# Two post-LayerNorms moved from row layout to feature-on-partition layout in a hybrid RWKV-7 / MLA encoder step

### What is the reference?

```
def _layernorm(x, g, b):
    mu = jnp.mean(x, -1, keepdims=True)
    var = jnp.mean(jnp.square(x - mu), -1, keepdims=True)
    return (x - mu) * lax.rsqrt(var + LN_EPS) * g + b

def _post(x, mix, ln1_g, ln1_b, w_up, w_down, ln2_g, ln2_b):      # mix = concat(rwkv, mla) @ w_out
    h = _layernorm(DEEPNORM_ALPHA * x + mix, ln1_g, ln1_b)
    f = jnp.einsum('blf,fd->bld', jnp.square(jax.nn.relu(jnp.einsum('bld,df->blf', h, w_up))), w_down)
    return _layernorm(DEEPNORM_ALPHA * h + f, ln2_g, ln2_b)
```

### What does the change do?

The two LayerNorms are computed with features on partitions. The residual rows come transposed: the prompt rows from a copy of the transposed bank in the prefix, the decode rows by eight element-wise DMAs at the head of the late stage. VectorE adds the residual straight from the two halves of the product's bank. The mean is a matmul with a matrix of 1/1024, ScalarE squares, VectorE adds four squares each, and a matmul with the same matrix adds the rest; the inverse root is computed on all 128 partitions. Gain and bias are per-partition scalars, one small load for all four rows of them. The output is stored transposed, and the host turns it.

```
+def transposed_rows(K):
+    return K["h"][:, :].rearrange("p (k n) -> p k n", k=KD)          # k_h is now [P, P + D]
 # prefix, turn_h
-                    copy(hT[0][:, ks, 0:rows_in(u)], bank[:, :, 0:rows_in(u)]).then_inc(S("h_hi"), 1)
+                    last = copy(hT[0][:, ks, 0:rows_in(u)], bank[:, :, 0:rows_in(u)])
+                    if u == OWN:
+                        last = copy(hT_own[:, ks, 0:P], bank[:, :, :])
+                    last.then_inc(S("h_hi"), 1)
 # SyncE, late stage, after the loop over loads() and ahead of the steps
+            if late:
+                for k in range(KD):
+                    sp.dma_start(transposed_rows(K)[:, k, P:MINE], io["h_sample"][:, P * k:P * k + P].rearrange("t p -> p t"),
+                                 allow_slow_non_contiguous=True)\
+                      .then_inc(out("h_sample"), 16)
 # SyncE, phase_mlp
-            sp.dma_start(h_s[:, :], io["h_sample"]).then_inc(S("rows_landed"), 16)
-            load_row("ln1_g")
-            load_row("ln1_b")
+            sp.dma_start(norms[:, :, :], io["norms"]).then_inc(S("norms_landed"), 16)
...
-            sp.dma_start(io["o_y"][0:P, :], h[:, :]).then_inc(io["stored"]("y"), 16)
-            sp.dma_start(io["o_y"][P:MINE, :], h_s[:, :]).then_inc(io["stored"]("y"), 16)
+            rows = io["o_y"].rearrange("(k p) n -> p k n", p=P)
+            for half in range(2):
+                ks = slice(4 * half, 4 * half + 4)
+                sp.wait_ge(S("y_on_vector"), half + 1)
+                sp.wait_ge(S("y_on_scalar"), half + 1)
+                sp.dma_start(rows[:, ks, :], back[:, ks, :]).then_inc(io["stored"]("y"), 16)
 # TensorE
                 for k in range(KD):
+                    if name == ("up", 0) and k % 4 == 0:
+                        pe.wait_ge(S("h1_lo"), k // 4 + 1)
                     last = product(...)
-            def turn_back(name, half):
...
+            def add_up(bank, x_, k):
+                return pe.matmul(bank[:, 0:MINE], mean_w[:, :], x_[:, k, :], start=k == 0, stop=k == KD - 1)
+            def spread_of_rows(bank, done):
+                for half in range(2):
+                    pe.wait_ge(S("partial"), 2 * done + half + 1)
+                    last = pe.matmul(bank[:, 0:MINE], mean_w[:, :], partial[half][:, :], start=half == 0, stop=half == 1)
+                last.then_inc(S("var_done"), 1)
             for q in range(N_OUT):
                 pe.wait_ge(S("w_lo"), q + 1)
-                for m in range(2):
-                    up(q, m, xT, ("out", 2 * q + m))
-                if q == N_OUT - 2:
-                    turn_back("out", 0)
-            turn_back("out", 1)
-            pe.wait_ge(S("h1_ready"), 2)
-            turn("h1", (h, h_s))
+                for m in range(2 * q, 2 * q + 2):
+                    up(q, m - 2 * q, xT, ("out", m))
+                    if m >= 2:
+                        J.wait_taken(pe, ("out", m - 2))
+                        add_up(banks[4], back, m - 2)
...
+            spread_of_rows(banks[5], 0)
 # ScalarE
-                    low_sum("out", m, back[:, m, :])
+            def squares(done):
+                for half in range(2):
+                    ks = slice(4 * half, 4 * half + 4)
+                    act.wait_ge(S("centred"), 2 * done + half + 1)
+                    act.activation(rowsT[:, ks, :], back[:, ks, :], ACT.Square).then_inc(S("squared"), 1)
+            for half in range(2):
+                act.wait_ge(S("scaled"), half + 1)
+                for k in range(4 * half, 4 * half + 4):
+                    last = act.activation(xT[:, k, 0, :], back[:, k, :], ACT.Identity, scale=norms[:, 0, k:k + 1], bias=norms[:, 1, k:k + 1])
+                last.then_inc(S("h1_hi"), 1)
 # VectorE
+            def residual(m, bank):
+                out = back[:, m, :]
+                step(dve.scalar_tensor_tensor(out, rowsT[:, m, :], ALPHA, bank[:, MINE:2 * MINE], ALU.mult, ALU.add))
+                return dve.tensor_tensor(out, out, bank[:, 0:MINE], ALU.add)
+            def centre(bank, done):
+                dve.wait_ge(S("mean_done"), done + 1)
+                for half in range(2):
+                    ks = slice(4 * half, 4 * half + 4)
+                    dve.tensor_tensor(back[:, ks, :], back[:, ks, :], wide_row(bank, half), ALU.subtract).then_inc(S("centred"), 1)
+                for half in range(2):
+                    dve.wait_ge(S("squared"), 2 * done + half + 1)
+                    dve.tensor_reduce(partial[half][:, :], rowsT[:, 4 * half:4 * half + 4, :].rearrange("p k n -> p n k"), X, ALU.add)\
+                       .then_inc(S("partial"), 1)
+            def root(bank, done):
+                dve.wait_ge(S("var_done"), done + 1)
+                step(dve.tensor_scalar(var, bank[:, 0:MINE], LN_EPS, None, ALU.add))
+                rsqrt(dve, step, rstd, var, root_t)
+            def scaled(half):
+                ks = slice(4 * half, 4 * half + 4)
+                dve.tensor_tensor(back[:, ks, :], back[:, ks, :], wide_row(rstd, half), ALU.mult).then_inc(S("scaled"), 1)
...
+            centre(banks[4], 0)
+            root(banks[5], 0)
+            for half in range(2):
+                scaled(half)
+                for k in range(4 * half, 4 * half + 4):
+                    last = dve.tensor_scalar(rowsT[:, k, :], back[:, k, :], norms[:, 0, k:k + 1], norms[:, 1, k:k + 1], ALU.mult, ALU.add)
+                step(last)
+                dve.wait_ge(S("h1_hi"), half + 1)
+                ks = slice(4 * half, 4 * half + 4)
+                dve.tensor_tensor(xT[:, ks, 1, :], rowsT[:, ks, :], xT[:, ks, 0, :].bitcast(F32), ALU.subtract).then_inc(S("h1_lo"), 1)
...
             for m in range(KD):
-                dve.wait_ge(S("down_low"), m + 1)
-                dve.tensor_tensor(back[:, m, :], back[:, m, :], banks[m][:, 0:MINE], ALU.add).then_inc(S("down_summed"), 1)
-            for half in range(2):
-                residual("down", half)
-            norm("down", g["ln2_g"], g["ln2_b"], "y_ready")
+                dve.wait_ge(S("down_done"), m + 1)
+                residual(m, banks[m]).then_inc(S("down_summed"), 1)
+            centre(banks[0], 1)
+            root(banks[1], 1)
+            for half in range(2):
+                scaled(half)
...
```

More of the change, by code:

```diff
@@ L397, in kept_tensors @@
         "k_k": sb("k_kk", [P, W]), "k_a": sb("k_ka", [P, W]),
-        "kv_norm_g": sb("k_kvg", [P, KV_LORA]), "h": sb("k_h", [P, D]),
+        "kv_norm_g": sb("k_kvg", [P, KV_LORA]), "h": sb("k_h", [P, P + D]),
         "p": rows[:, 0:C_ALL], "p0": rows[:, C_ALL:2 * C_ALL], "x1": sb("k_x1", [P, D]),
@@ L480, in phase_mix @@
             ln_g, ln_b = K["ln"][:, 0, :], K["ln"][:, 1, :]
-            x = [K["h"], K["x1"]]
+            x, hT_own = [K["h"][:, P:P + D], K["x1"]], transposed_rows(K)
             hT = [sb(f"hT_{n}", [P, KD, P], F32R) for n in ("hi", "lo")]
@@ L1207, in _ @@
             if not late:
-                dve.memset(K["h"][0:SMP_ROW, :], 0.0).then_inc(S("x_zeroed"), 1)
+                dve.memset(x[0][0:SMP_ROW, :], 0.0).then_inc(S("x_zeroed"), 1)
                 dve.memset(laT[LORA:LORA + 1, :, :], 1.0).then_inc(S("ones_set"), 1)
@@ L1650, in phase_mlp @@
         S = Semaphores(nc, io["semaphores"], "c_")
-        work, mixed, h, h_s = K["work"], K["mixed"], K["h"], K["krT"][0:DEC_T, 0:D]
+        work, mixed, rowsT = K["work"], K["mixed"], transposed_rows(K)
         used = [0]
@@ L1662, in phase_mlp @@
         back = carve(KD * MINE).rearrange("p (k n) -> p k n", k=KD)
-        g = {"ln1_g": carve(D), "ln1_b": carve(D), "ln2_g": K["x1"][:, :], "ln2_b": carve(D)}
+        var, rstd, root_t = (carve(MINE) for _ in range(3))
+        mean_w, partial = carve(P), [carve(MINE) for _ in range(2)]
+        norms = carve(4 * KD).rearrange("p (m k) -> p m k", m=4)
         hid = sb("hid", [P, NF, 2, MINE], F32R)
@@ L1666, in phase_mlp @@
         xT = sb("xT", [P, KD, 2, MINE], F32R)
-        st, mv, rs, t = sb("st", [P, 2, 12]), sb("mv", [P, 2, 2]), sb("rs", [P, 2]), sb("t", [P, 2])
         banks = [ctx.enter_context(nc.psum_tensor(f"c_b{i}", [P, 512], F32)) for i in range(8)]
@@ L1678, in _ @@
         def _(sp):
-            sp.dma_start(h_s[:, :], io["h_sample"]).then_inc(S("rows_landed"), 16)
-            def load_row(n):
-                sp.dma_start(g[n][:, :], bcast(io[n][0])).then_inc(S(f"{n[0:3]}_landed"), 16)
-            load_row("ln1_g")
-            load_row("ln1_b")
+            sp.dma_start(norms[:, :, :], io["norms"]).then_inc(S("norms_landed"), 16)
             for q in range(EARLY, WEIGHTS):
@@ L1688, in _ @@
                 sp.dma_start(shaped(raw[q % RAW], q), source(io, q)).then_inc(S(f"w_landed{q % RAW}"), 16)
[L1689 to L1692, removed]
-            sp.dma_start(io["o_y"][0:P, :], h[:, :]).then_inc(io["stored"]("y"), 16)
-            sp.wait_ge(S("y_ready"), 2)
-            sp.dma_start(io["o_y"][P:MINE, :], h_s[:, :]).then_inc(io["stored"]("y"), 16)
```

(92 more changed lines are left out.)

### What does the profiler show before the change?

How to read it: one execution, slowest core, us unless ns; L and a number is a source line. 1 busy time by engine, 2 the same in 40 slices (tenths; PEclk the granted TensorE clock), 3 DMA queues, 4 the chain that set the end, 5 groups by cost and what they waited for, 6 DMA issues and landing times. The chain is left out here.

```text
span 816.5 us, 19414 instructions; the slowest of 8 cores (810.5 to 816.5 us)
## 1 busy us (share of the span) xinstructions
PE 697.7 (85%) x8267; PEld 541.4 (66%) x8267; DVE 493.8 (60%) x976; ACT 304.3 (37%) x596; POOL 107.2 (13%) x118
## 2 busy tenths in 40 slices
PE   5587989999999999977977696979886849999992
PEld 2265777777777777653664374656654839999992
DVE  5684667777777777555524436252253767885556
ACT  4213234343434434343422122332244416664430
POOL 0301100000000000000101221011000005771000
PEclk9996999999999999997979757686797959999997
DMA  8711020201010104240036000300006956977700
GB/s 255 202 36 33 24 56 3 56 4 58 3 58 2 32 3 109 78 133 10 2 91 144 4 2 3 110 2 1 7 1 189 244 189 183 281 259 249 267 1 29
DMA packets 40764, 69.62 MB, mean 85 GB/s; under 512 B 4084, under 2 KB 30772, under 8 KB 40680
## 3 DMA queue, kind: packets, MB, share of 16 engines
q1 hardware_dynamic: 40020, 68.06, 28.3%
q10 hardware_dynamic: 660, 0.34, 0.1%
HBM read 62.03 MB, written 1.25 MB: 77 GB/s over the span
## 5 line engine op out<-in xcount | busy, mean ns | idle before, releaser
L1711 PE MATMUL c_b<-c_xT,c_w_hi 128*128 128x288 f32 x320 | 83.6, 355 | 2.3 <-DVE c_xT L1839 1.2
L993 ACT ACTIVATE k_work<-e_R 128x256 f32<-128x256 f32 (+5 forms) x109 | 44.5, 421 | 101.1 <-PE e_R L794 60.8
L1712 PE MATMUL c_b<-c_xT,c_w_lo 128*128 128x144 f32 x320 | 75.4, 236 | 0.0
L1711 PEld LDWEIGHTS c_b<-c_xT,c_w_hi 128*128 128x128 f32 x320 | 63.3, 198 | 2.8 <-issue 2.8
L1712 PEld LDWEIGHTS c_b<-c_xT,c_w_lo 128*128 128x128 f32 x320 | 64.3, 201 | 0.0
L1711 PE MATMUL c_b<-c_hid,c_w_hi 128*128 128x288 f32 x256 | 62.6, 340 | 1.7 <-POOL c_hid L1915 1.7
L686 PE MATMUL e_wide<-e_wh,e_hT_hi 128*128 128x480 f32 (+1 forms) x216 | 57.0, 407 | 7.7 <-ACT e_wh L993 5.5
L686 PE MATMUL e_wide<-e_wl,e_hT_hi 128*128 128x480 f32 (+1 forms) x216 | 56.6, 405 | 6.1 <-DVE e_wl L637 5.3
L794 PEld LDWEIGHTS e_R<-k_work 64*64 64x64 f32 x1792 | 43.9, 137 | 26.0 <-issue 15.5
L794 PE MATMUL e_R<-k_work 64*64 64x64 f32 x1792 | 54.2, 227 | 8.1 <-DVE k_work L1365 6.6
L1712 PE MATMUL c_b<-c_hid,c_w_lo 128*128 128x144 f32 x256 | 58.8, 230 | 0.0
(11 more groups left out here) (412 smaller groups left out, 1430.6 us busy)
## 6 DMA issues: line engine op xcount, KB each, us to landing
k_work<-w_up SPq DMA_DIRECT2D x6, 1024.0 KB, 11.7
k_work<-w_down SPq DMA_DIRECT2D x6, 1024.0 KB, 6.1
k_work<-w_all SPq DMA_DIRECT2D x5, 960.0 KB, 13.9
e_own_raw<-w_own SPq DMA_DIRECT2D x4, 1024.0 KB, 7.1
k_front<-w_up SPq DMA_DIRECT2D x3, 1024.0 KB, 6.8
k_rows<-w_up SPq DMA_DIRECT2D x3, 1024.0 KB, 6.8
k_ln<-w_down SPq DMA_DIRECT2D x3, 1024.0 KB, 6.4
k_cT<-w_down SPq DMA_DIRECT2D x3, 1024.0 KB, 6.1
```

The costliest lines, as they stand in the source:

```text
L993: copy = lambda out, in_, **more: act.activation(out, in_, ACT.Copy, **more)
L1711: pe.matmul(bank[:, 0:2 * MINE], hi, x_.rearrange("p a n -> p (a n)"), start=first, stop=False, skip_group_check=True)
L1712: return pe.matmul(bank[:, 0:MINE], lo, x_[:, 0, :], start=False, stop=last, skip_group_check=True)
```

### What were the times without the change?

| what | us |
|---|---|
| median of 3 runs (817.58 to 819.75) | 819.55 |
| the profiled execution's own time | 818.25 |
| its span on the slowest core, core 5 (the cores: 810.5 to 816.5) | 816.5 |
| TensorE busy in it | 697.7 (85%) |
| VectorE busy in it | 493.8 (60%) |
| ScalarE busy in it | 304.3 (37%) |
| TensorE busy from 680 to 780 us, granted clock 1.00 | 98.29 of 100 |
| TensorE busy from 640 to 666 us, granted clock 0.73 | 13.76 of 26 |
| TensorE busy from 803 us to the end | 0.00 |

### What happened to the run time?

Slower: a run takes 1.1% more time than it did.

| | before | after |
|---|---|---|
| median, us | 819.0 (817.58 to 819.75, 4 runs) | 829.71 (825.61 to 841.56, 4 runs) |
| ratio after to before, 95% interval | | 1.0113 (1.0088 to 1.0138) |
| the profiled execution's own time, us | 818.25 | 825.61 |
| its span on its slowest core, us | 816.5 (core 5) | 823.8 (core 1) |

The kernel became slower by 1.1%.

A forecast was written before the change was run, and what follows sets the result against it. The prediction took waits through VectorE with TensorE idle in the last stage, and one load of the stage before, as what matters: 819.5 us less 7, plus 0.5 for prefix copies, gives 813.0 us, range 808.0 to 836.0.

The forecast's parts named there:

- The load of the decode rows: Late stage: 16,384 four-byte elements, 1,024 per DMA engine, finish near 460 us, before VectorE reads the shifted rows at 463.3.
- the strongest way to the other side: Late stage: at 40 ns per element shifted rows land near 483 us, VectorE stands 20 us, kernel takes 832 us.
- The cheap case: Late stage: decode-row elements at 19 ns each arrive before VectorE's reading; held likelier by a little, kernel 813.0 us.
- 7 us saved at the first up products: Between output projection and MLP: first products start near 662 us instead of 670.0, then wait about a microsecond.
- Nothing lost at the end: End of last stage: VectorE's new chain of 5, 4, 3 and 2.5 us ends near 813.5 us, as before.
- Sum: Whole kernel: 819.5 us less 7, plus half a microsecond for the prefix copies, gives 813.0 us.

### Why was the prediction wrong?

The main cause of the measured outcome, 1.1% slower: the eight loads that bring the decode rows transposed, element by element, stand ahead of the shift of the decode request's own rows in SyncE's program. On the slowest core of the profiled execution their issues occupied SyncE for 30.8 us, the shifted rows came late, and VectorE stood for 15.6 us. It is shown from three sides: with nothing but the order of the two turned, the ratio to the kernel before went from 1.0113 to 0.9994 (0.9958 to 1.0029); with the same bytes in 64-byte runs in the same place, which leaves the rows untransposed, it was 0.997 (0.9945 to 0.9996); with these loads alone added to the old kernel it was 1.0147 (1.0066 to 1.0227).

Step by step:

- **The load of the decode rows.** This step failed. The prediction saw the mechanism and put the right reader at its end: 16,384 elements, 1,024 for each DMA engine, queued ahead of the shifted rows that VectorE reads. It set 19 ns per element as the likelier case, in time for that reading without loss, and named 40 ns, a wait of 20 us and 832 us as the strongest way to the other side. Measured were 28 to 30 ns per element (2,861 packets in 5 us on 16 engines; 30.8 us for 1,024), a wait of 15.6 us on the slowest core, and a late stage longer by 9.6 us on average. The 19 ns were busy time divided by packets. That is how long a packet occupies its engine, and not how soon the next one follows: while the elements were loaded the busy time per packet was only 8.4 ns, and the spacing 28. The cheap case had been read off the wrong column. The time between packets is what cost, and SyncE, which issues in order, was held for as long; whether the DMA engines or the issuing side sets the 28 ns, no run tells apart. Of the Trainium skill's page "DMA: Bandwidth & Descriptors", the section "Rules for kernel authors" says that a non-contiguous last dimension "Lowers to one descriptor per element"; the trace agrees, with 16,576 more packets under 512 B than before (20,660 against 4,084).
- **7 us saved at the first up products.** The sum was 8 us for an earlier start, less about a microsecond of waiting for the second half. From the last stage's begin the start fell from 45.3 to 37.9 us, by 7.4, and the wait is 1.12. Some of its terms missed both ways: on the slowest core the sums of the mean were there at 26.7 us into the stage where 27.3 had been counted, while centring, squares and reductions took 4.6 us instead of 4, and scaling, affine and split of the first half 3.4 instead of 2.75; that they nearly cancel is luck. The products that follow did not all profit. On three cores 18 of them instead of 12 ran at the lower level of the clock, 1.2 GHz, at 0.2 us more for each, and on four instead of two cores 7 more did so behind the 1.7 us pause ahead of the down products. Where the late stage is not delayed, in the kernel with the 64-byte runs, 16 to 18 ran slow, and the 7 later ones too, on all eight cores. There the last down product ends only 2.9 to 3.3 us earlier than on most cores before (172.3 to 172.7 us into the stage against 175.6), in the changed kernel 3.3 to 6.1. The saving was counted as if a product that starts 7 us earlier ends the stage 7 us earlier; the clock was not part of the sum. Why it falls on some cores and not on others stays open.
- **Nothing lost at the end.** This missed by 1.7 us: from the last down product to the end of the span it takes 17.8 us instead of 16.1. Mean and squares, counted at 4 us, take 5.3 on the slowest core: the two reductions over four squares were priced at 0.75 us like a plain 576-element operation and take 1.08 each, and VectorE waits 0.68 and 0.94 us for TensorE's sums. The scaling takes 3.0 instead of 2.5. The last operation ends about a microsecond later after that product than before (14.2 us against 13.2 on core 5, the same core in both), and from the last operation to the end it takes 3.8 us against 3.0. The last store now writes half of the output, where the old one wrote 16 rows; that this is the reason was not tried.
- **Sum.** For the new LayerNorms without the load's delay, 813.0 us meant a gain of 6.5 us; with the load in 64-byte runs the gain in the last stage is 1.6 us (190.3 against 192.0, means of 8 cores) and the ratio 0.997. So even the cheap case would have ended near 817.5, and the delay of the late stage put 9.6 us on top (both are means of the cores). The half microsecond for the copies in the prefix cannot be told from the spread of the late stage's begins, 411.2 to 417.6 us before and 411.4 to 415.6 after.

Open is why two cores lose 3 and 6 us in the late stage when the element-wise loads run behind the shift, where nobody waits for them: TensorE stops there for 2.20 and 4.14 us within a group of matmuls while a packet of instructions arrives between the small ones. That it waits for that packet was not tried, and a third core, which stops for 1.66 us, loses nothing in the end.

### What carries over to other kernels?

A load with one element per run is priced by the number of its elements and by who issues behind it on the same engine: here 16,384 elements of four bytes held the queue and the issuing engine for 31 us, for 64 KB. Put such a load behind everything that has a reader soon, or transpose on an engine that has the time (not tried here); and price packets by their spacing in a stretch in which the queue is never empty (window times engines over packets), not by busy time, which says nothing of the gaps. Behind an idle stretch of TensorE, a stage can return less than the earlier start of its first product: the first 12 to 18 products here ran at the lower clock, at 0.2 us more each, and on some cores more of them where they started earlier.

### What did the runs show of the hardware?

- DMA engines that are 30% busy (8.4 ns per packet) can belong to a queue that holds up its issuer: the spacing of four-byte elements was 28 ns, and the issues of the eight loads took from 20.8 us on one core to 36.6 on another in the same execution, with the loads moved behind the shift.
- With first products at 37.7 to 38.9 and at 41.0 to 41.1 us into the stage, full clock came at the same time on most cores, 47.2 to 48.1 us; on the others, with first products at 37.8 to 41.6, at 44.7 to 45.2. In the kernel before, with first products at 45.3, it came at 50.7 to 50.9.
- A `tensor_reduce` of four strided blocks of 144 took 1.08 us where a subtraction over the same 576 elements took 0.77.
